# The mixer's statements in another order on TensorE, VectorE and ScalarE

## The chip, the cores and the metric

The kernel runs on one core of a Trainium2 chip. The metric is the device time of one execution in microseconds (us); the time given is the median of several runs. All times below are in us from the start of the span of the profiled execution. TensorE is called PE in the rows, VectorE DVE, ScalarE ACT, GpSimd POOL and SyncE SP.

## The reference

Two transformer blocks run one after the other over 256 tokens of width 1024, all in float32. The order of the stages is: a layer of differential attention and pooling (`L0`), a feed-forward layer with a short convolution (`F0`), a layer of sliding-window attention (`L1`), a feed-forward layer (`F1`), and the second block: a feed-forward layer (`F2`), the mixer (`MIX`), a feed-forward layer (`F3`), and a final norm. The change is in the mixer alone:

```python
h = rms_norm_2(x, mix_norm[l])
proj = h @ w_in[l]
a, g, q, k, v, fl = jnp.split(proj, splits, axis=-1)
y_conv = conv_module(a, g, conv_w[l], conv_b[l], conv_ln_g[l], conv_ln_b[l])
y_attn = forgetting_attention(q.reshape(heads), k.reshape(heads), v.reshape(heads),
                              fl + forget_b[l].astype(fl.dtype))
y = jnp.concatenate([rms_norm_2(y_conv, out_norm_conv[l]),
                     rms_norm_2(y_attn, out_norm_attn[l])], axis=-1)
x = x + y @ w_out[l]
```

`conv_module` multiplies `a` by `sigmoid(g)`, convolves each of 512 channels over 31 tokens, normalises over the channels and applies `silu`. `forgetting_attention` is causal softmax attention with 8 heads of 64, whose scores get the difference of a running sum of `log_sigmoid(fl)`.

## The kernel before

**Numbers.** Every float32 factor of a large product is split into two parts, `hi` (rounded) and `lo` (the rest). A product is three matmuls (hi by hi, hi by lo, lo by hi) into one PSUM bank. Weights come in 168 chunks of 128 x 2048 in the order of use. SyncE loads chunk i into `raw`, ScalarE makes its high half (`high(i)`, line 1024), VectorE its low half (`low(i)`, line 1557), and TensorE uses it. There are three `raw` buffers and four slots of halves: the load of chunk i waits for `low(i - 3)`, and `high(i)` for the use of the chunk four places before it.

**The mixer's chunks.** `c0` is 120. Chunks 120 to 123 hold `a` and `g` for channel tiles 1, 2, 0, 3; 124 holds `fl`; 125, 126, 127 and 129 hold `q` and `k` of two heads each; 128 and 130 hold `v`; 131 to 134 are the rows of `w_out`; 135 on belongs to `F3`.

**What sets the order.** Each engine runs its statements in the order in which the function `mix` of its block writes them, and semaphores hold a statement until its inputs are there. An engine does nothing behind a statement that waits. The order is written out by hand in three lists, on TensorE (`mix` from line 828), ScalarE (from 1346) and VectorE (from 1932). GpSimd's list is short: the 31 steps of tile 0 of the convolution, with the four pairs of `factors` between them, then steps 20 to 30 of tile 3.

**The convolution.** Tiles 1 and 2 are done on VectorE, by `tap(i, j)`, which adds step j to a sum in PSUM. Tile 3's steps 0 to 19 are done on VectorE by `early(j)`, which adds in SBUF (tile `Y`, line 1563), reading two tiles of SBUF. Tile 0 and the rest of tile 3 are shared: ScalarE makes `products(i, a, b)` (line 1366) and GpSimd adds them to `Y` (line 2238). At most four products are ahead of GpSimd's adds. `gates(i)` takes `a` and `g` of tile i out of PSUM, `sigmoid(i)` and `glu(i)` finish the input.

**Attention.** `forget_sum`, `forget_log`, `forget_scan`, `forget_copy` and `forget_parts` make the running sum, on VectorE and ScalarE in turn. From it GpSimd's `factors(i)` make the tiles `LR` (lines 2315 and 2316), which `score(i)` needs besides `q` and `k` from `take_q(i)`. For each pair of heads i, `score(i)` on TensorE is followed by `bias_in(i)` on VectorE, which adds the mask and takes the maxima of the rows (line 1688: four main instructions, and four that read a maximum out), `exps(i)` on ScalarE (line 1158), `inverse(i)` on VectorE, `probs(i)` on ScalarE (line 1375), `turn(i)` on TensorE (six transposes, lines 582 and 586), `turned(i)` on ScalarE (the copies into `PT`), `value(i)` on TensorE and `out(i)` on ScalarE. `score(i)` waits for `bias_in(i - 1)`. All four `value(i)` use bank 7, so `value(i)` waits for `out(i - 1)`.

**The tail.** The norm of the attention needs four `att_sum(i)`, and the layer norm of the convolution four `conv_sum` (with `ones`), `center`, `conv_square` and `var_sum`; then `att_factor`, `conv_factor`, `spread`, `conv_silu`, `square`, `square_sum`. The last steps make `Mhi` and `Mlo` (`att_high`, `att_low`, `conv_high`, `conv_low`), the input of `w_out`. `rows(n, j)` multiplies chunk 131 + n by tiles 2j and 2j + 1; tiles 4 to 7 are attention.

The value that waits for the bank reads in the code:

```python
def value(i):
    pe.wait_ge(s_pta, 8 + i + 1)
    pe.wait_ge(s_ptb2, i + 1)
    pe.wait_ge(s_vt, 3 + i // 2 + 1)
    if i == 0:
        pe.wait_ge(s_rcol, 2)
    else:
        pe.wait_ge(s_o2, i)
    values(i % 2, 7, lambda m: 128 * i + 64 * m)
```

## Time and profile before

| | us |
|---|---|
| median of 3 runs | 1039.95 (1039.61 to 1040.26) |
| profiled execution, its time | 1040.13 |
| profiled execution, its span | 1038.3 |
| TensorE busy | 1011.9 (97% of the span) |
| VectorE, ScalarE, GpSimd busy | 748.1, 626.0, 357.1 |
| mixer on TensorE, first chunk to the start of `rows(3)` | about 734 to 840 |

The span is what the profiler saw of the engines; the execution's own time is 1.8 us longer. A timeline gives for each instruction, or for several alike in a row, the start, the time until the last one ends, and in brackets how long the engine had stood idle and what released it. Matmuls overlap, so their lengths add up to more than the time that they take; the distance of two starts tells more.

### The profile page before, as it was taken

What the parts mean: (1) busy time and instruction counts of PE and PEld (TensorE: products, weight loads), DVE (VectorE), ACT (ScalarE), POOL (GpSimd) and SP (SyncE); (2) the same over time, 40 slices, a digit from 0 to 9 for tenths busy, and PEclk for the clock granted to TensorE, in tenths of its full rate; (3) what the DMA queues carried; (4) which work ended last, traced back from release to release, by engine and by line L of the source; (5) the groups of instructions that cost most, each with busy time, mean ns of one, the idle gap of its engine ahead of it and who ended that gap; (6) DMA issues with size and microseconds to landing.
All of it is one profiled execution on the core that took longest, in us unless ns stands there. A gap on an engine that the chain in (4) does not pass through costs nothing.

```text
span 1038.3 us, 15900 instructions
## 1 busy us (share of the span) xinstructions
PE 1011.9 (97%) x6476; PEld 905.9 (87%) x6476; DVE 748.1 (72%) x1009; ACT 626.0 (60%) x880; POOL 357.1 (34%) x189
## 2 busy tenths in 40 slices
PE   7999999999998899999999999999999899999997
PEld 7889988888987798888888888888999698888885
DVE  5886999874587789988548666645799687666532
ACT  6776677663467477867427545444679866455531
POOL 1062176630100026665102555510176323554300
PEclk9999999999999999999999999999999899999999
DMA  9533565646341436555553755555342157555441
GB/s 351 216 126 124 225 267 193 207 139 255 130 162 41 143 122 234 212 203 203 185 185 128 255 180 203 189 181 217 128 158 98 58 182 268 171 198 203 129 155 40
DMA packets 27144, 183.45 MB, mean 177 GB/s; under 512 B 3009, under 2 KB 3137, under 8 KB 5825
## 3 DMA queue, kind: packets, MB, share of 16 engines
q1 hardware_dynamic: 26496, 181.40, 49.2%
q8 instruction: 51, 0.84, 0.3%
q10 hardware_dynamic: 576, 1.05, 0.3%
q14 instruction: 21, 0.16, 0.0%
HBM read 181.39 MB, written 1.05 MB: 176 GB/s over the span
## 4 chain that ended last, share of the span: by engine, by line
PE 83%; DVE 10%; ACT 4%; issue 1%; DMA 1%; SPq 0%; DVEq 0%; ACTq 0%
PE psum L329 82%; DVE wlo L1557 3%; ACT whi L1024 1%; DVE Pb L1688 1%; DVE psum L1563 1%; ACT Pb L1158 1%; DVE bias L1563 1%; DVE Y L1563 1%; DMA gain_x<-in_x 1%; DVE Pb L1560 1%; DVE QK L1563 1%; DVE G L1557 0%; DVE Cb L1563 0%; DVE st L1560 0%; DVE QR L1557 0%
## 5 line engine op out<-in xcount | busy, mean ns | idle before, releaser
L329 PE MATMUL psum<-G,whi 128*128 128x512 f32 (+1 forms) x1856 | 550.5, 358 | 7.9 <-DVE wlo L1557 7.9
L1557 DVE TENSOR_TENSOR wlo<-raw,whi 128x2048 fp32r<-128x2048 f32 (+1 forms) x170 | 388.6, 2301 | 178.7 <-ACT whi L1024 178.7
L329 PE MATMUL psum<-G,wlo 128*128 128x256 f32 x1568 | 441.9, 282 | 0.0
L1024 ACT ACTIVATE whi<-raw 128x2048 fp32r<-128x2048 f32 (+1 forms) x170 | 315.9, 1869 | 153.7 <-PE psum L329 138.3
L329 PEld LDWEIGHTS psum<-G,whi 128*128 128x128 f32 x1856 | 329.5, 189 | 61.7 <-DVE G L1563 6.5
L329 PEld LDWEIGHTS psum<-G,wlo 128*128 128x128 f32 x1568 | 296.7, 189 | 0.1
L329 PE MATMUL psum<-A,whi 128*128 128x512 f32 (+1 forms) x784 | 228.6, 354 | 0.0
L2238 POOL TENSOR_TENSOR A<-Ab,A 128x512 fp32r<-128x512 f32 x44 | 141.9, 3225 | 130.6 <-ACT A L1024 130.6
L329 PE MATMUL psum<-A,wlo 128*128 128x256 f32 x656 | 184.7, 282 | 0.0
L329 PEld LDWEIGHTS psum<-A,whi 128*128 128x128 f32 x784 | 138.3, 188 | 20.9
L2238 POOL TENSOR_TENSOR Ab<-Cb 128x512 f32<-128x512 f32 x44 | 113.2, 2573 | 107.0 <-ACT Cb L1067 106.4
L329 PEld LDWEIGHTS psum<-A,wlo 128*128 128x128 f32 x656 | 123.8, 189 | 0.0
L2238 POOL TENSOR_TENSOR acc<-sq 128x512 f32<-128x512 f32 x7 | 9.6, 1371 | 305.3 <-ACT sq L1046 292.4
L1563 DVE SCALAR_TENSOR_TENSOR Cb<-Hb,par,Cb 128x256 f32<-128x256 f32 x176 | 83.7, 535 | 0.7
L329 PE MATMUL psum<-whi,A 128*128 128x512 f32 x176 | 55.8, 396 | 0.0
L1122 ACT ACTIVATE Cb<-Hb,par 128x256 f32<-128x256 f32 x88 | 45.7, 591 | 16.6 <-DVE Hb L1557 16.6
L329 PE MATMUL psum<-Mhi,whi 128*128 128x256 f32 x192 | 55.0, 286 | 0.0
L1024 ACT ACTIVATE Cb<-psum 128x512 f32<-128x512 f32 x44 | 25.7, 589 | 48.5 <-PE psum L329 48.5
L329 PE MATMUL psum<-Mhi,wlo 128*128 128x256 f32 x192 | 53.7, 280 | 0.0
L329 PE MATMUL psum<-Mlo,whi 128*128 128x256 f32 x192 | 53.6, 279 | 0.0
L1557 DVE TENSOR_TENSOR Cb<-psum,Cb 128x512 f32<-128x512 f32 x44 | 29.8, 684 | 23.0 <-ACT Cb L1024 23.0
L2238 POOL TENSOR_TENSOR Y<-Y,Ob 128x256 f32<-128x256 f32 x41 | 35.1, 857 | 15.4 <-DVE Y L1563 10.1
(192 smaller groups left out, 1041.0 us busy)
## 6 DMA issues: line engine op xcount, KB each, us to landing
raw<-in_wst SPq DMA_DIRECT2D x165, 1024.0 KB, 5.0
bias<-in_bias_c SPq DMA_DIRECT2D x1, 2048.0 KB, 9.7
raw<-in_wst SPq DMA_DIRECT2D x3, 512.0 KB, 8.0
raw<-in_wst ACTq DMA_DIRECT2D x4, 256.0 KB, 6.5
out<-bias SPq DMA_DIRECT2D x4, 256.0 KB, 2.1
gain_x<-in_x SPq DMA_DIRECT2D x3, 256.0 KB, 6.7
bias<-in_bias_a SPq DMA_DIRECT2D x1, 512.0 KB, 7.8
bias<-in_invcnt SPq DMA_DIRECT2D x1, 512.0 KB, 8.0
```

Of the source, the lines that this page charges most:

```text
L329: return pe.matmul(o, a, b, start=start, stop=stop, skip_group_check=True)
L1024: return act.activation(o, i, ACT.Copy)
L1122: act.activation(Cb[:, p % 2, e, :], Hb[:, p % 2, e, 2:S + 2], ACT.Identity, scale=col(f"conv{conv}", 2 * 44 + ch), bias=col(f"convb{conv} ...
L1158: last = act.activation(Pb[:, e, m, c0:c1], Pb[:, e, m, c0:c1], ACT.Exp, bias=st[:, e, 4 + k_:5 + k_], accum_out=st[:, e, 8 + k_:9 + k_])
L1557: return dve.tensor_tensor(o, a, b, op)
L1560: return dve.tensor_scalar(o, a, s1, None, op)
L1563: return dve.scalar_tensor_tensor(o, a, s, b, op0, op1)
L1688: dve.tensor_tensor_reduce(Pb[:, e, m, c0:c1], bank[banks[m]][:, c0:c1], bias_of(m)[:, S - nk:S], 1.0, init_of(m), ALU.add, ALU.max, st[:, ...
L2238: return pool.tensor_tensor(o, a, b, op)
```

## The change

Nothing is computed otherwise, and no instruction is added or removed. In the three hand-written lists of the mixer the same statements stand in another order. GpSimd's list and SyncE's loads are as they were. The places that matter below:

On TensorE, from `score(3)` on (`score(3)` reads `QK` and `LR`, `turn` is lines 582 and 586, `value` reads `PT,Vt`, `conv_sum` reads `Y,cst`). The kernel before:

```order
4525 L329 MATMUL psum<-PT,Vt 64x128 [waits s_vt,s_rcol,s_ptb_mix,s_pta]
4526 L329 MATMUL psum<-PT,Vt 64x128 x5
4527 L329 MATMUL psum<-Y,cst 128x256 [waits s_vt,s_tapp]
4528 L582 MATMUL psum<-cst,Pb 128x128 [waits s_pta,s_prob_mix]
4529 L582 MATMUL psum<-cst,Pb 128x128 x3
4530 L586 MATMUL psum<-cst,Pb 128x128 [waits s_ptb_mix]
4531 L586 MATMUL psum<-cst,Pb 128x128
4532 L329 MATMUL psum<-PT,Vt 64x128 [waits s_vt,s_o2,s_ptb_mix,s_pta]
4533 L329 MATMUL psum<-PT,Vt 64x128 x5
```

The changed kernel, at the same place:

```order
4525 L329 MATMUL psum<-PT,Vt 64x128 [waits s_vt,s_rcol,s_ptb_mix,s_pta]
4526 L329 MATMUL psum<-PT,Vt 64x128 x5
4527 L329 MATMUL psum<-Y,cst 128x256 [waits s_vt,s_tapp]
4528 L329 MATMUL psum<-PT,Vt 64x128 [waits s_vt,s_o2,s_ptb_mix,s_pta]
4529 L329 MATMUL psum<-PT,Vt 64x128 x5
4530 L582 MATMUL psum<-cst,Pb 128x128 [waits s_pta,s_prob_mix]
4531 L582 MATMUL psum<-cst,Pb 128x128 x3
4532 L586 MATMUL psum<-cst,Pb 128x128 [waits s_ptb_mix]
4533 L586 MATMUL psum<-cst,Pb 128x128
```

`value(1)` now stands ahead of `turn(2)`; `turn(1)` has left the stretch for a place ahead of chunk 130.

On VectorE, from `take_q(3)` (two instructions into `QK`) to `bias_in(3)` (lines 1688); `Y<-UP,par,Y` is `early`, `psum<-UP,par,psum` is `tap`, `wlo<-raw,whi` a low half. The kernel before:

```order
492 L1563 SCALAR_TENSOR_TENSOR QK<-psum,R 128x256
493 L1557 TENSOR_TENSOR QK<-psum,R 128x256
494 L1563 SCALAR_TENSOR_TENSOR psum<-UP,par,psum 128x256 x2
495 L1563 SCALAR_TENSOR_TENSOR Y<-UP,par,Y 128x256
496 L1563 SCALAR_TENSOR_TENSOR psum<-UP,par,psum 128x256
497 L2035 RECIPROCAL st<-st 128x4
498 L1563 SCALAR_TENSOR_TENSOR psum<-UP,par,psum 128x256
499 L1563 SCALAR_TENSOR_TENSOR Y<-UP,par,Y 128x256 x3
500 L1557 TENSOR_TENSOR wlo<-raw,whi 128x2048
501 L1563 SCALAR_TENSOR_TENSOR Y<-UP,par,Y 128x256 x2
502 L1688 ISA Pb,st<-psum,cst 128x128
```

The changed kernel:

```order
500 L1563 SCALAR_TENSOR_TENSOR QK<-psum,R 128x256
501 L1557 TENSOR_TENSOR QK<-psum,R 128x256
502 L1563 SCALAR_TENSOR_TENSOR Y<-UP,par,Y 128x256
503 L1563 SCALAR_TENSOR_TENSOR psum<-UP,par,psum 128x256
504 L1563 SCALAR_TENSOR_TENSOR Y<-UP,par,Y 128x256
505 L1563 SCALAR_TENSOR_TENSOR psum<-UP,par,psum 128x256
506 L1563 SCALAR_TENSOR_TENSOR Y<-UP,par,Y 128x256
507 L1563 SCALAR_TENSOR_TENSOR psum<-UP,par,psum 128x256 x2
508 L1563 SCALAR_TENSOR_TENSOR Y<-UP,par,Y 128x256 x2
509 L1688 ISA Pb,st<-psum,cst 128x128
```

The low half (of chunk 131) has left the stretch for a place behind `tap(2, 26)`, and the steps `early(15)` to `early(19)`, which stood behind `bias_in(3)`, stand ahead of it. Five taps went the other way.

On ScalarE, from `forget_copy` (into `LR`) on, one piece of the difference; `whi<-raw` is a high half, `Ob<-UP,par` a product:

```order
 L1366 ACTIVATE Ob<-UP,par 128x256 [waits s_tapp,s_up30,s_glu]
 L1366 ACTIVATE Ob<-UP,par 128x256 [waits s_tapp]
+L1024 ACTIVATE whi<-raw 128x2048 [waits s_used,s_raw2]
+L1024 ACTIVATE whi<-raw 128x2048 [waits s_used,s_raw0]
 L1024 ACTIVATE LR<-T 128x256 [waits s_cum1]
-L1024 ACTIVATE whi<-raw 128x2048 [waits s_used,s_raw0]
```

The high halves of 128 and 129 now stand ahead of the copy; the one of 128 stood further ahead, that of 129 behind it.

The diff, cut to the statements that are spoken of:

```diff
@@ TensorE @@
                 score(1)
                 pe.wait_ge(s_qk, 8 + 2)
                 tokens_first(0, c0 + 8)
-                turn(0)
                 score(2)
                 pe.wait_ge(s_qk, 8 + 3)
                 half(1, c0 + 9, 0)
+                turn(0)
                 half(1, c0 + 9, 1)
+                turn(1)
                 pe.wait_ge(s_vt, 4)
                 tokens_first(0, c0 + 10)
                 score(3)
-                turn(1)
                 value(0)
                 conv_sum(0, 0)
+                value(1)
                 turn(2)
-                value(1)
                 turn(3)
-                conv_sum(1, 1)
                 value(2)
                 att_sum(0)
                 att_sum(1)
+                conv_sum(1, 1)
+                value(3)
                 conv_sum(2, 2)
-                value(3)
                 conv_sum(3, 3)
...
@@ ScalarE @@
                 forget_log()
                 products(0, 12, 14)
+                high(c0 + 8)
+                high(c0 + 9)
                 forget_copy()
...
                 act.wait_ge(s_used, USED[MIX_CHUNK["v0"]])
                 take_v(3, 0, 0)
+                exps(u0 + 2, 2)
+                turned(0)
                 products(0, 25, 28)
                 products(0, 28, 30)
...
                 take_v(4, 1, 0)
-                probs(2)
-                turned(1)
+                products(3, 23, 25)
                 exps(u0 + 3, 0)
                 out(0)
+                products(3, 25, 27)
                 probs(3)
...
                 att_high(0)
                 att_high(1)
+                high(c0 + 13)
                 conv_factor(0, 0)
                 conv_silu(0)
                 conv_silu(1)
+                conv_silu(2)
                 att_high(2)
-                high(c0 + 14)
-                conv_silu(2)
                 conv_silu(3)
+                att_high(3)
...
@@ VectorE @@
                 low(c0 + 3)
+                gates(1)
                 low(c0 + 4)
-                gates(1)
                 glu(1)
...
+                low(c0 + 6)
                 tap(2, 0)
                 gates(0)
-                low(c0 + 6)
+                low(c0 + 7)
                 glu(0)
-                low(c0 + 7)
...
                 forget_scan()
-                early(1)
+                low(c0 + 8)
                 forget_parts()
...
+                early(18)
+                early(19)
+                bias_in(3)
                 tap(2, 20)
...
-                low(c0 + 11)
...
                 tap(2, 26)
+                low(c0 + 11)
                 tap(1, 30)
```

## Rows read from the trace of the kernel before

**Rows 1.** the page: busy time of TensorE, and the chain that ended last, by engine

```profile
PE 1011.9 (97%) x6476; PEld 905.9 (87%) x6476; DVE 748.1 (72%) x1009; ACT 626.0 (60%) x880; POOL 357.1 (34%) x189
...
PE 83%; DVE 10%; ACT 4%; issue 1%; DMA 1%; SPq 0%; DVEq 0%; ACTq 0%
```

**Rows 2.** windows of 20 us: length, busy time of PE, PEld, DVE, ACT, POOL, clock, DMA, GB/s

```profile
790.00:810.00 20.00, 16.60 (x142) 15.35 (x141) 19.72 (x57) 19.11 (x54) 8.29 (x12) 0.96 0.31 106
```

**Rows 3.** TensorE's timeline, scores and turn(0): start, us, instruction, [idle before <-releaser]

```profile
774.88 0.48 PE L329 MATMUL psum<-QK 64*128 64x128 f32 x2
...
779.58 0.46 PE L329 MATMUL psum<-QK 64*128 64x128 f32 x2 [0.23 <-DVE st L1688]
...
787.50 0.48 PE L329 MATMUL psum<-QK 64*128 64x128 f32 x2
```

**Rows 4.** TensorE's timeline from score(3)'s end to rows(0)

```profile
801.86 0.66 PE L582 MATMUL psum<-cst,Pb 128*128 128x128 f32 x4
...
806.95 1.12 PE L329 MATMUL psum<-PT,Vt 128*64 128x128 f32 x12 [1.86 <-ACT T L1393]
809.61 1.09 PE L582 MATMUL psum<-cst,Pb 128*128 128x128 f32 x4 [1.54 <-ACT PT L1024]
...
811.90 2.03 PE L329 MATMUL psum<-PT,Vt 128*64 128x128 f32 x12
...
817.06 0.70 PE L329 MATMUL psum<-Y,cst 128*128 128x256 f32 x2
...
819.94 1.56 PE L329 MATMUL psum<-UP,cst 128*128 128x256 f32 x6 [0.52 <-ACT UP L1419]
821.37 0.36 PE L329 MATMUL psum<-Mhi,whi 128*128 128x256 f32 x1
```

**Rows 5.** windows of 2 us of TensorE alone: length, busy time, granted clock, DMA share, GB/s

```profile
808.00:810.00 2.00, 0.46 (x3) 0.59 0.00 0
810.00:812.00 2.00, 2.00 (x9) 0.50 0.01 4
```

**Rows 6.** VectorE's timeline from chunk 131's low half to the last tap

```profile
799.86 2.28 DVE L1557 TENSOR_TENSOR wlo<-raw,whi 128x2048 fp32r<-128x2048 f32 x1
...
802.98 0.28 DVE L1688 CUSTOM_DVE_ANT_0 Pb<-psum,cst 128x128 f32<-128x128 f32 x1
...
806.77 3.22 DVE L1563 SCALAR_TENSOR_TENSOR psum<-UP,par,psum 128x256 f32<-128x256 f32 x8
...
811.86 0.48 DVE L1563 SCALAR_TENSOR_TENSOR Y<-UP,par,psum 128x256 f32<-128x256 f32 x1
```

**Rows 7.** the early steps by tile (ns min/median/max), one of them, and GpSimd's timeline

```profile
L1563 DVE SCALAR_TENSOR_TENSOR Y<-UP,par,Y x19: 455/484/1035, 770.8 to 806.4; 128x256 f32<-128x256 f32 x19
...
794.39 1.03 DVE L1563 SCALAR_TENSOR_TENSOR Y<-UP,par,Y 128x256 f32<-128x256 f32 x1
...
781.13 2.67 POOL L2315 TENSOR_SCALAR LR<-T,cst 128x256 fp32r<-128x256 f32 x1
...
791.75 5.16 POOL L2238 TENSOR_TENSOR Y<-Y,Ob 128x256 f32<-128x256 f32 x6 [0.34 <-ACT Ob L1366]
```

**Rows 8.** timelines of VectorE (the scan) and GpSimd (the scores' factors)

```profile
769.79 1.04 DVE L1984 TENSOR_TENSOR_SCAN T<-T 128x256 f32<-128x256 f32 x1
...
772.61 0.72 POOL L2315 TENSOR_SCALAR LR<-T,cst 128x256 fp32r<-128x256 f32 x1 [1.24 <-DVE T L1563]
```

**Rows 9.** ScalarE's timeline: exps(3)

```profile
804.41 0.40 ACT L1158 ACTIVATE Pb<-Pb,st 128x128 f32<-128x128 f32 x1 [0.89 <-DVE st L1560]
```

**Rows 10.** timelines behind the tail: ScalarE, VectorE, TensorE

```profile
821.54 0.48 ACT L1431 ACTIVATE Rt<-psum,eps 128x256 f32<-128x256 f32 x1 [0.43 <-PE psum L329]
...
825.09 1.90 ACT L1024 ACTIVATE whi<-raw 128x2048 fp32r<-128x2048 f32 x1
...
839.48 0.76 DVE L1557 TENSOR_TENSOR Mlo<-Y,Mhi 128x256 fp32r<-128x256 f32 x2
...
840.39 0.36 PE L329 MATMUL psum<-Mhi,whi 128*128 128x256 f32 x1
```

134 lines of the change are left out of this document (63 added, 71 removed).

## The prediction

> **What bounds the kernel now.** The first view to read is the page. TensorE is busy for 97% of the span and holds 83% of the chain that ended last [rows 1], so time is saved only where TensorE waits or runs at a lower clock. The second is the table of windows, for the stage that the change touches: between 790 and 810 VectorE is the fuller engine, with 19.7 of 20 us busy, and TensorE drops to 16.6 [rows 2]. The third is TensorE's timeline there. The reader sees one short wait at `score(1)` (0.23 us), and then three in the tail between `score(3)` and `rows(0)`: 1.86 us before `value(1)`, 1.54 us before `turn(3)`, 0.52 us before the second pair of `var_sum` [rows 3, 4]. The windows show a granted clock of 0.59 of full at 808 to 810 and of 0.50 at 810 to 812, the lower of the two levels, 1.2 GHz [rows 5]; by the lengths of the matmuls it lasts until `value(3)`, some 6 us. `value` takes 2.0 us there and 1.1 us elsewhere [rows 4]. So waits (4.2 us) and the lower clock (about 2.5 us, below) are all that an order can win: no instruction is added or removed, 6476 matmuls stay.
>
> **The start of the stage.** `gates(1)` goes ahead of the low half of chunk 124, `gates(0)` behind that of 126. The first adds of GpSimd then start some 2 us later but no longer beside a low half, and one such meeting stretched a 0.55 us operation to 2.67 us [rows 7]; I count this as even. The costly move is another one. ScalarE now makes the high halves of 128 and 129 (1.81 us each, start to start, from a row of 1.90 [rows 10]) ahead of `forget_copy`, and VectorE makes the low half of 128 (2.20 us [rows 6]) ahead of `forget_parts`. Before, the factors of the scores begin at 772.61 on GpSimd and take 1.25 us for the first pair (0.72 of it the first factor [rows 8]). `forget_scan`, whose scan ended at 770.83 [rows 8], stays where it was, since the three steps put ahead of it pay for the low half that leaves; with its end near 770.9, the low half is done at 773.1, `forget_parts` (0.85) at 774.0. The first pair is ready at 775.3. `score(0)` stood at 774.9 [rows 3] and now waits 0.4 to 0.5 us. Against that, `bias_in(0)` comes 0.4 us earlier, so the 0.23 us at `score(1)` goes. Net +0.1 to +0.3 on TensorE.
>
> **TensorE's middle.** `turn(1)`, 0.80 us [rows 4], goes ahead of chunk 130, and `turn(0)` behind `score(2)`. This moves work and removes none: `score(3)` ends at 801.86 + 0.8 = 802.6, and the tail has 0.8 less to do. But the tail waits anyway, so this buys nothing by itself. `score(2)`, which ended at 788.9 (start 787.50 [rows 3], 1.4 us long), ends at 788.2.
>
> **VectorE up to the last maxima.** This is the term that decides. Before, `bias_in(3)` starts at 802.98 [rows 6] and its maxima are ready 1.3 us later. Now `bias_in(2)` follows `score(2)`: 788.3, done at 789.6. Between it and `bias_in(3)` stand twelve PSUM taps (8 in 3.13 us, 0.39 each [rows 6]: 4.7 us), `take_q(3)` and `inverse(2)` (0.75) and twelve `early` steps, but no longer the low half of 131 (2.20 us). At 0.40 us for an `early`, VectorE would be through at 799.9 and wait for `score(3)` until 802.0. That is the gain that the order holds: 1.0 us at `bias_in(3)`.
>
> An `early` does not always take 0.40 us. The nineteen that add in SBUF last 0.455 to 1.035 us in the trace, with a median of 0.484 [rows 7]; the long ones, as the one of 1.03 us at 794.39, are those beside the adds of GpSimd, which in the run of before are over at 796.9 (both [rows 7]). So an `early` beside GpSimd costs 0 to 0.58 us more; I take 0.40, as most rows there are nearer to the long end. Before, five stood beside them; now it is all up to `early(17)`, since GpSimd finishes its 31 adds near 801. Ten of the twelve at 0.80 and two at 0.45 make 8.9 us: 789.6 + 4.7 + 0.75 + 8.9 = 804.0. GpSimd pauses for some 1.5 us near 794, because the products 25 to 29 now stand behind `turned(0)` on ScalarE; this frees one or two, hence 803.6. `bias_in(3)` is then 0.6 us later than before, not 1.0 earlier.
>
> A rule of the Trainium skill bears on this. In SBUF — State Buffer, Who interferes with whom, a VectorE instruction with two SBUF inputs and a GpSimd instruction that reads SBUF exclude one another, and the later one is blocked for the whole of the other. The rows agree, 1.035 us against 0.455 for the same shape. By that rule the stretch ends at 803.6 or later, without it at 802.0.
>
> **ScalarE to the tail.** ScalarE's queue now has the product (3, 24) ahead of `exps(3)`. It waits for GpSimd's add (3, 20), and that for `early(19)`: 803.6 + 0.1 + 0.85 (add) + 0.45 (product) = 805.0; the maxima are ready at 804.9. `exps(3)` starts at 805.0 instead of 804.41 [rows 9]. `value(1)` shares bank 7 and waits for `out(0)`, right behind `exps(3)`: it came 2.54 us after the start of `exps(3)`, so at 807.5 instead of 806.95. Now `turn(2)` stands behind `value(1)`, so its copy `turned(2)`, which released `turn(3)` before [rows 4], can't start before 807.5 + 1.1 + 0.8 = 809.4; ScalarE itself arrives after two products and `probs(3)` at 809.5. `turn(3)` goes from 809.61 to 809.9: **+0.3**.
>
> **The tail.** From `turn(3)` to the end of `conv_sum(3, 3)` TensorE has 8.0 us without a gap, 809.61 to 817.6 [rows 4], and the same statements stand there in another order. TensorE's wait before `value(1)` grows from 1.9 to 3.2 us (804.3 to 807.5), so I expect the clock to fall again, and the 8.0 us to stay. VectorE's last tap, at 811.86 [rows 6], comes at 804.9 + 18 x 0.39 + 0.5 + 2.2 = 814.6, since the low half of 131 now stands here; `conv_sum(2, 2)` needs it at 816.8. GpSimd's last add is at about 815.7, `conv_sum(3, 3)` at 817.3. Both are covered by 1.6 us or more; at the full clock this cover is gone. Then come the four `center` and `var_sum`: `rows(0)` at 821.4 + 0.3 = 821.7.
>
> **Behind the tail.** The high half of 133 (1.8 us) now stands between `att_high(1)` and `conv_factor(0, 0)`. ScalarE had 0.43 us idle there [rows 10], so the factor comes 1.4 us later. `high(134)` no longer stands in the middle of the `conv_silu`, which gives 1.8 back, but VectorE now holds two `att_low` among the squares. By my count the last square is 0.4 us later, and `rows(1)` with it: **+0.4**. The last tile, `conv_low(3)`, ended at 840.24 with `rows(3)` at 840.39 [rows 10]; now it is due at 840.5 to 841 and `rows(3)` at 841.1, so the cover stays a few tenths. TensorE has no wait behind it to the end, so all is carried through.
>
> **Sum.** 0.3 (up to `turn(3)`, in which the start of the stage is contained) + 0.4 = +0.7 us on the profiled run's 1040.13, which is 0.18 above the median of the runs: **1040.8 us**.
>
> **Rivals.**
> 1. The clock stays up, or GpSimd is out of VectorE's way. For it: `value(1)` and two turns now run in one piece, with a wait of only 0.7 us behind. Against it: the wait ahead of them is the longest of the stage. At the full clock the four slow statements give back 0.5 + 0.45 + 0.9 + 0.7 = 2.5 us, but the last tap (814.6) and GpSimd's last add (815.7) hold `conv_sum(3, 3)` until 816.2: -1.4, with the +0.4 behind it 1039.1. With `bias_in(3)` at 802.0 as well, the last tap comes at 813, value and sums move 0.6 to 0.8 more, 1038.4; if the high half of 133 costs nothing either, 1037.8.
> 2. Slower: `early` steps beside GpSimd, ahead of `bias_in(3)`. Fourteen of them (6 to 19) stand between `inverse(1)` and it. I put their surcharge at 0.40 for ten; each tenth more on all is 1.4 us, and there is no cover, as TensorE waits on this chain alone. At the longest row, 0.58 on every one, `bias_in(3)` starts 3 us later, and with a wait of over 5 us the clock comes back later: 1043.5 to 1044. It decides from a mean surcharge of 0.5 on.
> 3. The order does nothing: one wait is traded for another of its size. This is what my sum says, in effect.
>
> **How the numbers follow.** The forecast, within 1.5 us of the sum, has 0.45. Rival 1 has 0.28, of which 0.18 end more than 0.2% faster. Rival 2 has 0.27, of which 0.25 are more than 0.2% slower. 0.2% is 2.1 us, about what a measurement of this kernel can tell from no change. So faster 0.18, same 0.57, slower 0.25. The range reaches from rival 1 to the middle of rival 2: 1037.9 to 1043.3.
>
> **What would show it.** In the profile of the changed kernel: the wait before `score(0)` about 0.4 us, for GpSimd's `LR`; the `early` rows at a median of 0.7 to 0.9; `bias_in(3)` starting at 803 to 804, and not right behind `score(3)`; a wait of about 3 us before `value(1)`, released by `out(0)`; the clock at half after it; `rows(1)` 8.0 us behind `rows(0)` instead of 7.6. The prediction is wrong if `bias_in(3)` starts at 802, if the clock stays at full, or if TensorE waits at `turn(1)` for `turned(0)`, where I have it fit by 0.1 us.

## The result and the profile after

| | kernel before | changed kernel |
|---|---|---|
| median of 20 runs each | 1039.76 us (1039.3 to 1040.26) | 1038.53 us (1037.20 to 1038.83) |
| profiled execution, its own time | 1040.13 us | 1037.42 us |
| its span | 1038.3 us | 1035.6 us |
| granted clock, mean of the span | 0.996 | 0.999 |

The ratio is 0.9985, with a 95% interval of 0.9979 to 0.9991: the change saves 1.2 us, 0.15%. The forecast was 1040.8: 2.3 us too high, and on the wrong side of the kernel before. The time lies in the range and within the 0.2% that were called "same".

The twenty times of the changed kernel lie in two groups with nothing between them: 8 from 1037.20 to 1037.55 with a granted clock of 0.999, and 12 from 1038.37 to 1038.83 with 0.997 to 0.998. The profiled execution, read below, is of the first group. Ahead of the stage, where nothing is changed, it is already 0.3 us earlier than the one of before; what follows accounts for some 2.4 us.

The page first. TensorE has 2.5 us less busy time than in [rows 1], with the same 6476 matmuls, so some of them ran at another clock, and GpSimd's additions have come into the chain that ended last, with 1%:

```profile
PE 1009.4 (97%) x6476; PEld 903.7 (87%) x6476; DVE 748.0 (72%) x1009; ACT 626.2 (60%) x880; POOL 354.2 (34%) x189
...
PE 82%; DVE 8%; ACT 6%; issue 2%; POOL 1%; DMA 1%; SPq 0%; DVEq 0%; POOLq 0%; ACTq 0%
```

TensorE's timeline, to be laid beside [rows 3] and [rows 4]. The rows are `score(0)`, `score(3)`, `value(0)`, `conv_sum(0,0)`, `value(1)`, `turn(2)`, `turn(3)`, `value(2)`, `conv_sum(2,2)`, `conv_sum(3,3)`, the second `var_sum` and `rows(0)`:

```profile
774.75 0.46 PE L329 MATMUL psum<-QK 64*128 64x128 f32 x2
...
800.66 0.49 PE L329 MATMUL psum<-QK 64*128 64x128 f32 x2
...
802.07 1.15 PE L329 MATMUL psum<-PT,Vt 128*64 128x128 f32 x12
803.14 0.70 PE L329 MATMUL psum<-Y,cst 128*128 128x256 f32 x2
806.19 1.12 PE L329 MATMUL psum<-PT,Vt 128*64 128x128 f32 x12 [2.35 <-ACT T L1393]
807.24 0.66 PE L582 MATMUL psum<-cst,Pb 128*128 128x128 f32 x4
...
808.86 0.63 PE L582 MATMUL psum<-cst,Pb 128*128 128x128 f32 x4 [0.74 <-ACT PT L1024]
...
809.66 1.11 PE L329 MATMUL psum<-PT,Vt 128*64 128x128 f32 x12
...
813.45 0.70 PE L329 MATMUL psum<-Y,cst 128*128 128x256 f32 x2
814.30 0.70 PE L329 MATMUL psum<-Y,cst 128*128 128x256 f32 x2 [0.15 <-POOL Y L2238]
...
817.18 1.56 PE L329 MATMUL psum<-UP,cst 128*128 128x256 f32 x6 [0.52 <-ACT UP L1419]
818.60 0.35 PE L329 MATMUL psum<-Mhi,whi 128*128 128x256 f32 x1
```

Three things are to be seen. `score(0)` and `score(1)` wait for nothing. The tail has a longer wait before `value(1)` (2.35 us for 1.86) and a shorter one before `turn(3)` (0.74 for 1.54). And `value(2)` takes 1.11 us where it took 2.03. From `turn(3)` to `conv_sum(3,3)` it is now 5.44 us (814.30 - 808.86), where it was 7.45 (817.06 - 809.61 in [rows 4]). The windows of TensorE say the same; compare [rows 5]:

```profile
804.00:806.00 2.00, 0.00 (x0) 1.00 0.00 0
...
808.00:810.00 2.00, 1.25 (x12) 1.00 0.00 0
810.00:812.00 2.00, 2.00 (x17) 1.00 0.01 4
```

TensorE does nothing at all from 804 to 806 and the clock does not fall in this execution.

VectorE's timeline, beside [rows 6]: two `early` steps end the work ahead of the maxima, then it waits 1.61 us for `score(3)`; then the maxima, eight taps, the low half of 131 in its new place, and the last tap:

```profile
799.35 0.99 DVE L1563 SCALAR_TENSOR_TENSOR Y<-UP,par,Y 128x256 f32<-128x256 f32 x2
801.95 0.29 DVE L1688 CUSTOM_DVE_ANT_0 Pb<-psum,cst 128x128 f32<-128x128 f32 x1 [1.61 <-PE psum L329]
...
805.64 3.20 DVE L1563 SCALAR_TENSOR_TENSOR psum<-UP,par,psum 128x256 f32<-128x256 f32 x8
808.75 2.28 DVE L1557 TENSOR_TENSOR wlo<-raw,whi 128x2048 fp32r<-128x2048 f32 x1
...
812.91 0.48 DVE L1563 SCALAR_TENSOR_TENSOR Y<-UP,par,psum 128x256 f32<-128x256 f32 x1
```

The `early` steps of the stage by tile, beside the first of [rows 7]; their median is 0.485 us, not 0.7 to 0.9:

```profile
L1563 DVE SCALAR_TENSOR_TENSOR Y<-UP,par,Y x14: 472/485/787, 786.5 to 799.9; 128x256 f32<-128x256 f32 x14
```

From the timelines, the longest of them between the last two groups of maxima, the five additions of GpSimd that it falls among, and the first of these alone:

```profile
796.08 0.79 DVE L1563 SCALAR_TENSOR_TENSOR Y<-UP,par,Y 128x256 f32<-128x256 f32 x1
...
794.68 4.57 POOL L2238 TENSOR_TENSOR Y<-Y,Ob 128x256 f32<-128x256 f32 x5 [1.98 <-ACT Ob L1366]
...
794.68 1.02 POOL L2238 TENSOR_TENSOR Y<-Y,Ob 128x256 f32<-128x256 f32 x1 [1.98 <-ACT Ob L1366]
```

ScalarE's `exps(3)` and GpSimd's last four additions of tile 3, which end at 814.25:

```profile
803.65 0.40 ACT L1158 ACTIVATE Pb<-Pb,st 128x128 f32<-128x128 f32 x1 [0.35 <-DVE st L1560]
...
810.87 3.38 POOL L2238 TENSOR_TENSOR Y<-Y,Ob 128x256 f32<-128x256 f32 x4 [2.73 <-ACT Ob L1366]
```

Before, GpSimd stood idle for 10 us until `early(19)` and then made all eleven additions of tile 3 in one piece, up to 816.41. The trace of the kernel before, GpSimd's timeline:

```profile
806.99 9.42 POOL L2238 TENSOR_TENSOR Y<-Y,Ob 128x256 f32<-128x256 f32 x11 [10.08 <-DVE Y L1563]
```

That row was not among those that I had drawn on: it ends 0.65 us ahead of `conv_sum(3,3)`, so a second chain was nearly as late as TensorE's own.

### The profile page after: what moved, and what is told of

Read it like the earlier page. It is cut to its first block, busy times and chain, and to the rows that moved or that the text cites. A ratio compares the mean times of both kernels' runs of the same rounds, so it can differ in the third digit from the quotient of the medians.

```text
span 1035.6 us, 15900 instructions
## 1 busy us (share of the span) xinstructions
PE 1009.4 (97%) x6476; PEld 903.7 (87%) x6476; DVE 748.0 (72%) x1009; ACT 626.2 (60%) x880; POOL 354.2 (34%) x189
## 4 chain that ended last, share of the span: by engine, by line
PE 82%; DVE 8%; ACT 6%; issue 2%; POOL 1%; DMA 1%; SPq 0%; DVEq 0%; POOLq 0%; ACTq 0%
PE psum L329 82%; DVE wlo L1557 2%; ACT whi L1024 1%; POOL Y L2238 1%; ACT Pb L1158 1%; DVE bias L1563 1%; DVE Pb L1688 1%; DVE Pb L1560 1%; DMA gain_x<-in_x 1%; DVE QK L1563 0%; DVE QR L1557 0%; DVE G L1557 0%; DVE Cb L1563 0%; ACT Ob L1366 0%; ACT PT L1024 0%
## 5 line engine op out<-in xcount | busy, mean ns | idle before, releaser
L329 PEld LDWEIGHTS psum<-whi,A 128*128 128x128 f32 x176 | 33.1, 188 | 8.0
```

The source lines that it names most:

```text
L329: return pe.matmul(o, a, b, start=start, stop=stop, skip_group_check=True)
```

## The experiments

Each ratio is against the kernel before, timed beside it. The experiments were timed in four groups; the medians of the kernel before in them were 1039.81, 1039.54, 1039.89 and 1039.67, so medians of different groups compare within some 0.3 us. Diffs are cut to the lines that matter; an ellipsis marks a cut.

**1. TensorE's list apart from the other two.** The changed kernel with TensorE's list as before:

```diff
...
-                turn(1)
                 pe.wait_ge(s_vt, 4)
                 tokens_first(0, c0 + 10)
                 score(3)
+                turn(1)
                 value(0)
                 conv_sum(0, 0)
-                value(1)
                 turn(2)
+                value(1)
...
```

> TensorE's list of the kernel before, VectorE's and ScalarE's of the changed one. Theory C (the gain is VectorE's: bias_in(3) right behind score(3)): score(3) ends 0.8 us earlier without turn(1) ahead of it, bias_in(3) starts near 801.2, but ScalarE's turned(1) then waits for turn(1) until about 802 and holds exps(3) back to about 805: 1038.5 to 1039.8. Rival D (the gain is that of TensorE's order): all of the gain goes, 1039.8 or more.

Measured: 1044.59 us, 1.0045 [1.0031, 1.0058]. It lies on rival D's side, but neither theory had its size: six us slower than the changed kernel. TensorE waits for the factors of the scores (1.6 us), for `take_v` (1.28), for VectorE's taps (1.12), besides the two known waits, and the clock is at half from 810 to about 820. The first four of its waits in the stage (total, times, longest):

```profile
PE psum L329 <- ACT T L1393: 1.7, 1, 1.7
PE psum L329 <- POOL LR L2316: 1.6, 1, 1.6
PE psum L329 <- ACT Vt L1165: 1.3, 1, 1.3
PE psum L329 <- DVE Y L1563: 1.1, 1, 1.1
```

and one of the windows of TensorE:

```profile
814.00:816.00 2.00, 1.21 (x3) 0.50 0.42 78
```

The reverse, the kernel before with TensorE's list of the changed kernel alone:

```diff
...
+                turn(1)
                 pe.wait_ge(s_vt, 4)
                 tokens_first(0, c0 + 10)
                 score(3)
-                turn(1)
...
```

> TensorE's list of the changed kernel, VectorE's and ScalarE's of the kernel before. Theory C: turn(1), now ahead of chunk 130 at about 794.2, waits for turned(0), which ScalarE makes at 799.7 in its old list: some 5.5 us of wait on TensorE, of which 1 to 2 us come back in the tail: 1043 to 1045. Rival D: TensorE's order is worth something by itself, 1039 or less.

Measured: 1046.83 us, 1.0067 [1.0054, 1.0081]. The wait stands where it was expected, at `turn(1)`, but it is longer, and the time is 2 us above what I gave:

```profile
800.61 1.09 PE L582 MATMUL psum<-cst,Pb 128*128 128x128 f32 x4 [5.64 <-ACT PT L1024]
```

So the 1.2 us are not a sum of parts. TensorE's list without the other two, and the other two without it, each cost 5 to 7 us. VectorE's and ScalarE's lists were not tried apart from each other.

**2. Is the upper group of times the clock?** The changed kernel with 17 matmuls into a bank that nobody reads, in TensorE's pause before `value(1)`:

```diff
                 conv_sum(0, 0)
+                fill(17)
                 value(1)
```

> The changed kernel with 17 matmuls of 256 columns into the unused bank 0, in TensorE's wait ahead of value(1) (2.35 us; 17 x 0.118 = 2.0 us). Their result is overwritten. Theory A (the two groups of times of the changed kernel, 1037.2 to 1037.6 and 1038.4 to 1038.8, are executions in which TensorE's clock stays up or falls in the tail): the filling keeps the clock up, all executions lie in one group at 1037.2 to 1037.6, granted clock 0.999. Rival B (the groups come from something else): still two groups, median 1037.9 to 1038.7.

Measured: 1037.43 us (1037.19 to 1038.11), 0.9978 [0.9969, 0.9987]. No instruction of the stage starts earlier than in the profile of the changed kernel (`value(1)` 806.25, `turn(3)` 808.91), and the median is 1.1 us lower: 8 of 11 runs are at 1037.2 to 1037.5 and none above 1038.11. So theory A holds for the upper group from 1038.4 on. It does not hold to the letter: three runs lie apart at 1037.98 to 1038.11, and no trace shows why. In this execution the pause does no harm by its length, only by what the clock can do behind it.

```profile
803.57 2.38 PE L329 MATMUL psum<-G 128*128 128x256 f32 x17
806.25 1.11 PE L329 MATMUL psum<-PT,Vt 128*64 128x128 f32 x12 [0.30 <-ACT T L1398]
```

Whether two waits of middling length do it as well as one long and one short:

```diff
-                value(1)
                 turn(2)
+                value(1)
                 turn(3)
```

> The changed kernel with turn(2) ahead of value(1) on TensorE again. ScalarE's turned(2) does not start earlier for it, so no statement of the tail should start earlier or later but turn(2). Theory A (the length and place of TensorE's waits decide on the clock): the two waits are then 1.7 and 1.6 us, as in the kernel before, the clock falls in all executions, and all lie in the upper group, 1038.4 to 1038.9. Rival B: two groups as in the changed kernel, median 1037.9 to 1038.6.

Measured: 1038.25 us (1037.49 to 1039.78), 0.9989 [0.9980, 0.9998]: a spread from the lower group to above the upper one, where theory A expected one upper group. The median is rival B's. The waits were 1.69 and 1.55 us, nearly those of [rows 4], and yet the clock stayed up in the profiled execution. So the lengths of the waits alone do not decide it.

And `out(0)`, which releases `value(1)`, ahead of `exps(3)`:

```diff
+                out(0)
                 exps(u0 + 3, 0)
-                out(0)
```

> The changed kernel with out(0) ahead of exps(3) on ScalarE. value(1) then starts near 803.8 instead of 806.2. Theory E (behind that wait the last tap of VectorE, at 813.4, and GpSimd's last add set the end of the tail): conv_sum(3, 3) only 0.2 to 0.4 us earlier, the clock stays up in all executions, 1037.0 to 1037.4 in one group. Rival F (the wait ahead of value(1) sets the end of the tail): 1.5 to 2.4 us earlier than the changed kernel, 1035.5 to 1036.

Measured: 1038.05 us (1037.80 to 1038.44), 0.9983 [0.9975, 0.9992], a miss: it is above both expectations, which had the clock up. The wait before `value(1)` shrinks to 0.21 us and turns up again before `turn(3)`, whose start gains only 0.54 us; this time the clock fell behind it, as the window of TensorE below the two rows of its timeline shows:

```profile
803.92 1.11 PE L329 MATMUL psum<-PT,Vt 128*64 128x128 f32 x12 [0.21 <-ACT T L1393]
...
808.32 0.63 PE L582 MATMUL psum<-cst,Pb 128*128 128x128 f32 x4 [2.48 <-ACT PT L1024]
```

```profile
810.00:812.00 2.00, 2.00 (x8) 0.50 0.01 4
```

**3. What held the tail of the kernel before?** The same filling there, 13 and 10 matmuls in its two pauses:

```diff
                 turn(2)
+                fill(13)
                 value(1)
+                fill(10)
                 turn(3)
```

> The kernel before with matmuls of 256 columns into the unused bank 0 in TensorE's two waits of the tail: 13 ahead of value(1) (1.86 us) and 10 ahead of turn(3) (1.54 us). Their result is overwritten. Theory A (the lower clock is a part of the difference): the clock stays up, 0.999; turn(3) starts where it did, and the four statements behind it take 2.5 us less, of which 1 to 2 us reach the end: 1037.8 to 1038.8. Rival G (the clock costs next to nothing here, since copies, taps and adds set the pace): 1039.3 to 1039.8.

Measured: 1039.78 us, 1.0004 [0.9995, 1.0013]. A miss: the clock is up (0.999) and nothing is won. `conv_sum(3,3)` starts only 0.45 us earlier than in [rows 4], since it now waits for GpSimd's eleven additions:

```profile
816.61 0.70 PE L329 MATMUL psum<-Y,cst 128*128 128x256 f32 x2 [1.51 <-POOL Y L2244]
```

To test that, the same kernel without the last three of them:

```diff
+                        if i == 3 and j >= 28:
+                            pool.wait_ge(s_tapp, POOL_TAPS[i, j] - 1)
+                            pool.memset(bias[:, 0:64], 0.0).then_inc(s_tapp, 1)
+                            continue
                         TT(Y[:, i, :], Y[:, i, :], PR[:, (PRODUCTS[i, j] - 1) % 4, :], ALU.add).then_inc(s_tapp, 1)
```

> The kernel before with 23 dummy matmuls in TensorE's two pauses (that alone: 1039.78, no gain, conv_sum(3,3) waiting 1.51 us for GpSimd), and GpSimd's last three adds of tile 3 left out (28 to 30; a memset of 64 columns stands in their place, so the output of that tile lacks three taps). Theory G: in the kernel before GpSimd's chain, eleven adds from 806.99 to 816.41 behind early(19), sets conv_sum(3,3) nearly together with TensorE's own at half clock; with both shortened the sum starts at 815.1 to 815.3, 1.3 to 1.5 earlier: 1038.2 to 1038.6. Rival: VectorE's taps or ScalarE's queue is next within 0.5: 1039.2 to 1039.6.

Measured: 1038.13 us, 0.9986 [0.9977, 0.9995], 0.07 us below the expected range. The wait is gone, and the sum starts at 814.5 (in this execution the stage itself begins some 0.5 us earlier than in the one with the filling alone). In the kernel before, the half clock and GpSimd's chain were two causes side by side, and to remove the half clock alone bought nothing. To shorten GpSimd's chain alone was not tried; in [rows 4] TensorE does not wait for it.

The kernel before shows the same without any filling. Of its 33 executions timed beside this run, nine had a granted clock of 0.999, as the filled ones have, and they took 1039.51 to 1039.94 us, with the median of all 33.

**4. The low half of 131.** The changed kernel with this one statement of VectorE back in its old place:

```diff
                 inverse(2)
+                low(c0 + 11)
                 early(13)
...
                 tap(2, 26)
-                low(c0 + 11)
```

> The changed kernel with one statement put back: VectorE makes the low half of chunk 131 ahead of early(13) again, and so ahead of bias_in(3). Theory C (VectorE has 1.6 us in hand ahead of bias_in(3)): of 2.2 us 0.6 show, bias_in(3) starts at 802.5, exps(3) 0.5 to 0.6 later; the last tap comes 1.6 us earlier, which GpSimd's last add makes worth 0.1: 1038.9 to 1039.3 median. Rival H (my prediction's surcharge on the early steps, so nothing in hand): bias_in(3) starts 2.2 us later, 1040 or more.

Measured: 1040.17 us, 1.0003 [0.9994, 1.0012]. All the gain is gone, and more than I had given to it. `exps(3)` is 1.26 us later (804.91), and the clock is at half from 807 to 813 (TensorE's timeline, and one of its windows):

```profile
807.45 2.00 PE L329 MATMUL psum<-PT,Vt 128*64 128x128 f32 x12 [3.02 <-ACT T L1393]
```

```profile
808.00:810.00 2.00, 2.00 (x14) 0.50 0.00 0
```

The same with 22 filling matmuls in that pause separates order from clock:

```diff
                 conv_sum(0, 0)
+                fill(22)
                 value(1)
```

> The changed kernel with the low half of 131 back ahead of early(13), and 22 matmuls into a bank that nobody reads in the pause before value(1). With the low half back alone the time was 1040.17, 1.6 over the changed kernel, with half the clock from 807 to 813. Theory: of this only 1.26 is the order (exps(3) at 804.9 instead of 803.65), the rest the clock: at the full clock conv_sum(3,3) at 815.4, 1038.6 to 1038.9, 1.2 to 1.4 over the changed kernel with dummies (1037.43). Rival (as with dummies in the kernel before): another chain, GpSimd's last adds or VectorE's taps, holds the sum: 1039.5 to 1040.2.

Measured: 1038.71 us, 0.9991 [0.9982, 1.0000], as expected. By the medians, 1.3 us of the statement's price are order (1038.71 against 1037.43, both with filled pauses) and 1.5 are clock (1040.17 against 1038.71).

The opposite test, the kernel before with only this statement moved:

```diff
                 early(12)
-                low(c0 + 11)
                 early(13)
...
                 tap(2, 26)
+                low(c0 + 11)
                 tap(1, 30)
```

> The kernel before with one statement moved: VectorE makes the low half of 131 behind tap(2,26), not ahead of early(13). Theory: VectorE is then ready for bias_in(3) 2.2 us earlier and starts it when score(3) and turn(1) on TensorE let it, at 801.9 instead of 802.98; exps(3), value(1) and turn(3) follow by 1.1, early(19) and with it GpSimd's eleven adds of tile 3 as well (816.4 to 815.3), the last tap comes 1.1 later at 813.0. conv_sum(3,3) at 815.9 or, at full clock, 815.4 instead of 817.06: 1038.3 to 1038.7. So one statement of the change would bring nearly all of its gain. Rival: the gain needs TensorE's and ScalarE's new lists too; then within 0.3 of the kernel before.

Measured: 1041.58 us (1040.52 to 1042.28), 1.0013 [1.0004, 1.0022]. A miss by 3 us, and the most instructive run. `bias_in(3)` did come earlier (802.24) and `turn(3)` too, at 809.10. But in its new place the low half falls among GpSimd's additions. GpSimd's timeline, the whole row and then the one addition beside the low half, and VectorE's row of it:

```profile
806.47 11.29 POOL L2238 TENSOR_TENSOR Y<-Y,Ob 128x256 f32<-128x256 f32 x11 [9.09 <-DVE Y L1563]
...
809.97 2.59 POOL L2238 TENSOR_TENSOR Y<-Y,Ob 128x256 f32<-128x256 f32 x1
...
809.39 2.58 DVE L1557 TENSOR_TENSOR wlo<-raw,whi 128x2048 fp32r<-128x2048 f32 x1
```

The eleven take 11.29 us for 9.42, and one of them 2.59 for 0.73. `tap(1,30)` stands behind the low half too, so `conv_sum(1,1)` waits 2.48 us for VectorE, and the clock falls. In the changed kernel the same low half runs from 808.75 to 811.03, where GpSimd has no product to add until 810.87. In the kernel before, this place is a bad one; which part of the rest of the change makes it good, ScalarE's order of the products or the earlier `early(19)`, was not tried.

**5. The `early` steps beside GpSimd.** The changed kernel with GpSimd's additions 16 to 30 of tile 0 left out (a memset stands in the place of each):

```diff
+                        if i == 0 and j >= 16:
+                            pool.wait_ge(s_tapp, POOL_TAPS[i, j] - 1)
+                            pool.memset(bias[:, 0:512], 0.0).then_inc(s_tapp, 1)
+                            continue
```

> The changed kernel without GpSimd's adds 16 to 30 of the convolution's tile 0: each is a memset of a scratch tile, about as long, which reads no SBUF, so this part of the sum is left out. Theory I (an early step is held only by a GpSimd instruction that reads SBUF): all early steps from 787 to 800 take 0.47 to 0.49 us, those beside memsets too; VectorE is ready for bias_in(3) 0.9 us earlier, near 799.4, and waits for score(3); the time stays, 1037.2 to 1038.8. Rival J (any GpSimd work beside it stretches an early): rows of 0.57 to 0.85 remain.

Measured: 1038.05 us (1037.33 to 1039.48), 0.9986 [0.9976, 0.9996]. None of the `early` steps is long any more (567 ns at most), and VectorE waits longer for `score(3)` instead (the steps by tile, then the maxima in VectorE's timeline):

```profile
L1563 DVE SCALAR_TENSOR_TENSOR Y<-UP,par,Y x14: 477/479/567, 786.8 to 799.7; 128x256 f32<-128x256 f32 x14
```

```profile
802.58 0.29 DVE L1688 CUSTOM_DVE_ANT_0 Pb<-psum,cst 128x128 f32<-128x128 f32 x1 [2.44 <-PE psum L329]
```

What is left of the surcharge lies in VectorE's slack.

The profiled execution of this run took 1039.18 us and is one in which the clock fell, behind a wait of 2.50 us. TensorE's timeline at `value(1)` and `conv_sum(3,3)`, and one of its windows:

```profile
806.97 1.85 PE L329 MATMUL psum<-PT,Vt 128*64 128x128 f32 x12 [2.50 <-ACT T L1393]
...
816.05 0.70 PE L329 MATMUL psum<-Y,cst 128*128 128x256 f32 x2 [0.24 <-POOL Y L2238]
```

```profile
808.00:810.00 2.00, 2.00 (x12) 0.50 0.00 0
```

Its lists are those of the changed kernel. From `value(1)` to `conv_sum(3,3)` it takes 9.08 us, and the changed kernel with its clock up 8.11 (806.19 to 814.30). So a fall of the clock costs some 1.0 us here, about the distance of the two groups of times of the changed kernel.

VectorE's slack isn't free for `early` steps, though. `early(18)` and `early(19)` behind `bias_in(3)`:

```diff
-                early(18)
-                early(19)
                 bias_in(3)
+                early(18)
+                early(19)
```

> The changed kernel with early(18) and early(19) behind bias_in(3) instead of ahead of it. bias_in(3) starts no earlier for it (it waits 1.6 us for score(3) anyway). Theory Q (ScalarE's queue): GpSimd's add (3,20) waits for early(19), which now ends at 804.2 instead of 800.3; the products (3,23) and (3,24), ahead of exps(3) in ScalarE's queue, wait for that add: exps(3) at 805.6 to 806.0 instead of 803.65, value(1) at about 808.3, clock at half, conv_sum(3,3) 2.5 to 3 later: 1039.8 to 1040.8. Rival: the adds have slack, exps(3) stays within 0.4 of 803.65 and the time within 0.4 of the changed kernel.

Measured: 1041.26 us (1040.03 to 1041.58), 1.0010 [1.0001, 1.0019], by theory Q, and somewhat more than it gave. GpSimd waits for `early(19)`, the product (3,24) for GpSimd's addition, `exps(3)` in ScalarE's queue for the product, and `value(1)` for `out(0)` behind it:

```profile
804.89 5.92 POOL L2238 TENSOR_TENSOR Y<-Y,Ob 128x256 f32<-128x256 f32 x7 [3.74 <-DVE Y L1563]
...
805.64 0.51 ACT L1366 ACTIVATE Ob<-UP,par 128x256 f32<-128x256 f32 x1 [2.25 <-POOL Y L2238]
...
808.58 2.00 PE L329 MATMUL psum<-PT,Vt 128*64 128x128 f32 x12 [4.25 <-ACT T L1393]
```

**6. A version that beats both.** The first attempt brings `turn(3)` forward and moves the low half behind the last tap:

```diff
+                out(0)
                 exps(u0 + 3, 0)
-                out(0)
-                products(3, 25, 27)
+                products(3, 25, 26)
                 probs(3)
                 turned(2)
+                products(3, 26, 28)
                 out(1)
                 turned(3)
-                products(3, 27, 28)
...
                 turn(2)
+                fill(15)
                 turn(3)
...
                 tap(2, 26)
-                low(c0 + 11)
...
                 tap(2, 30)
+                low(c0 + 11)
                 center(0)
```

> The changed kernel with four more edits: out(0) ahead of exps(3); the products 25 to 28 of tile 3 and turned(2) in another order on ScalarE (25 behind exps(3), turned(2) right behind probs(3), then 26 and 27, ahead of turned(3)); the low half of 131 behind the last tap; 15 matmuls into a bank that nobody reads in TensorE's pause ahead of turn(3). Theory: in the changed kernel three chains end within 0.2 us of each other at conv_sum(3,3), TensorE's own from turn(3), GpSimd's last add and VectorE's last tap; all three move: turn(3) 808.9 to 807.9, GpSimd's last add 814.2 to 813.1, last tap 812.9 to 810.8. So conv_sum(3,3) at 813.2 to 813.4, rows(0) 0.9 to 1.1 earlier, no half clock: 1036.3 to 1036.6. Rival: the low half of 131 behind the last tap holds the four center steps back (it ends at 813.0, beside the sum) or the tail behind conv_sum(3,3) is set by ScalarE's queue: then no more than 0.3 is won over the changed kernel with dummies alone (1037.4), 1037.1 to 1037.4.

Measured: 1038.48 us, 0.9986 [0.9977, 0.9994]. A miss. `turn(3)` came at 807.99 and the last tap at 810.77, as expected; the clock stayed up; but one of GpSimd's last three additions stood beside the low half, and the sum waited for it:

```profile
811.17 2.38 DVE L1562 TENSOR_TENSOR wlo<-raw,whi 128x2048 fp32r<-128x2048 f32 x1
...
811.55 2.59 POOL L2243 TENSOR_TENSOR Y<-Y,Ob 128x256 f32<-128x256 f32 x1
...
815.05 0.70 PE L329 MATMUL psum<-Y,cst 128*128 128x256 f32 x2 [1.15 <-POOL Y L2243]
```

The same without the line `fill(15)`:

> The same without the 15 dummy matmuls. TensorE then pauses 2 us ahead of turn(3). Theory that the low clock behind a pause costs only what is on TensorE's own chain: 1.0 to 1.3 us more than with dummies where the clock falls, 1037.4 to 1037.8. Rival, that GpSimd's last add holds the sum as it does in the kernel before: the same as with dummies within 0.4.

Measured: 1038.78 us (1038.12 to 1039.77), 0.9989 [0.9980, 0.9998]. The clock fell (0.53 of full at 812 to 814), and that cost 0.3 us. GpSimd's additions end at 815.48 here and TensorE reaches the sum at about 815.8, so nearly all that the fall cost was time in which TensorE would have waited for them; the rival was right, as in the kernel before.

The swap of `out(0)` with the pause ahead of `turn(3)` filled, and the low half where the changed kernel has it:

```diff
+                out(0)
                 exps(u0 + 3, 0)
-                out(0)
...
                 turn(2)
+                fill(19)
                 turn(3)
```

> The changed kernel with out(0) ahead of exps(3) and 19 matmuls into a bank that nobody reads in the pause that this opens ahead of turn(3) (2.48 us). Theory: with that swap alone turn(3) came 0.5 us earlier, but at half the clock; at the full clock conv_sum(3,3) is at 813.9 (GpSimd's last four adds, partly beside the low half, end at 813.8), 0.4 earlier than in the changed kernel with its pause before value(1) filled: 1036.9 to 1037.3. Rival: the clock falls in spite of the dummies, or their own time delays turn(3): 1037.6 to 1038.2.

Measured: 1037.73 us (1037.42 to 1038.18), 0.9981 [0.9972, 0.9990]: the rival's time, but not by what the rival names. The clock stayed up, and `turn(3)` starts 6.39 us behind `value(0)` (808.49 and 802.10), as without the filling (808.32 and 801.94: 6.38). The sum came right behind GpSimd, whose last four additions, partly beside the low half, took 3.89 us for 3.38 and ended at 814.4; it started at 814.46.

Last, the low half at a time when GpSimd has nothing to add:

```diff
+                out(0)
                 exps(u0 + 3, 0)
-                out(0)
-                products(3, 25, 27)
+                products(3, 25, 26)
                 probs(3)
                 turned(2)
                 out(1)
+                products(3, 26, 28)
                 turned(3)
-                products(3, 27, 28)
...
                 turn(2)
+                fill(15)
                 turn(3)
...
                 tap(1, 27)
+                low(c0 + 11)
...
                 tap(2, 26)
-                low(c0 + 11)
```

> The changed kernel with out(0) ahead of exps(3), ScalarE's products 25 to 27 of tile 3 regrouped (25 behind exps(3), 26 and 27 behind out(1)), 15 matmuls into a bank that nobody reads ahead of turn(3), and the low half of 131 behind tap(1,27), from 806.9 to 809.1, where GpSimd has no product to add. In the run with that low half behind the last tap, GpSimd's last three adds took 4.33 us instead of 2.5, and conv_sum(3,3) waited 1.15 us for them. Theory B (a low half and a GpSimd add exclude each other, the later one is blocked): now no add is blocked by it, the last add ends at 813.4, turn(3) at 808.0, conv_sum(3,3) at 813.2 to 813.6, 0.8 to 1.0 earlier than in the changed kernel with dummies alone (1037.4): 1036.4 to 1036.8. Rival: the adds are slow there for another reason, GpSimd's last add ends at 814 or later and nothing is won: 1037.2 to 1037.8.

Measured: **1037.24 us** (1036.88 to 1037.60), 0.9977 [0.9968, 0.9986], the lowest median of all; from the changed kernel with its pause filled (1037.43, in another group) it can't be told apart. Theory B holds for the additions: five in 4.22 us, none blocked. The time misses the expected 1036.4 to 1036.8 and is at the edge of the rival's, though GpSimd's last addition ends at 813.55 and not at 814 or later. Other chains are next: ahead of the tail's sums TensorE waits 0.44 us for ScalarE's copy into `PT`, and then 0.19 us for VectorE's last tap, which the low half ahead of it puts at 813.18:

```profile
809.33 4.22 POOL L2243 TENSOR_TENSOR Y<-Y,Ob 128x256 f32<-128x256 f32 x5 [2.33 <-ACT Ob L1371]
...
813.72 1.13 PE L329 MATMUL psum<-Y,cst 128*128 128x256 f32 x4 [0.19 <-DVE Y L1568]
```

## Why the prediction was wrong

**The step that failed is the term for VectorE up to the last maxima**: "Ten of the twelve at 0.80 and two at 0.45", a surcharge of 0.40 us on each `early` step beside GpSimd. The mechanism is there; its size was wrong. Twelve `early` steps stand between `bias_in(2)` and `bias_in(3)`, and in the trace they pay 0.8 us together, not 4. Only five of the twelve are stretched by an addition, by 0.1 to 0.3 us each, and all five ended 0.28 to 0.29 us after the end of the addition beside them; alone a step takes 0.47 to 0.48. So the surcharge is what is left of the addition when the step starts, less 0.2. The longest here, at 796.08, had 0.51 us of an addition before it and took 0.79. Where the step began first, the addition paid: the one at 794.68, 0.05 us behind a step, took 1.02 us for 0.73. The row of 1.03 us from which I argued [rows 7] was one that began just as an addition did (794.40 to 795.13), the dearest meeting in these traces. In the trace of the kernel before, 0.80 is about the mean of the six stretched steps (0.54 to 1.03); I gave it to every step beside GpSimd, as if each would meet an addition near its start. In the trace VectorE is through at 800.3, and `bias_in(3)` starts at 801.95 right behind `score(3)`, against 803.6 forecast. The rule of the Trainium skill (SBUF — State Buffer, Who interferes with whom), that the later instruction is blocked until the other has ended, agrees with these rows up to the 0.2 us: a blocked step ends 0.28 us after the addition, where it takes 0.47 alone. I had priced it as if the other nearly always started at the same moment. It costs little where the other lasts 0.73 us and has mostly run already, and much where it is a low half: 2.59 us for 0.73 in the two runs that put one beside an addition.

**The start of the stage.** Forecast +0.1 to +0.3 with a wait of 0.4 to 0.5 before `score(0)`. There is none. The scan took 0.69 us, not 1.04 as in [rows 8], and the first factor starts at 773.34, so the pair was ready about 774.6. Wrong, by some 0.4 us. The 0.23 us at `score(1)` went, as forecast.

**TensorE's middle.** Right: `turn(1)` did not wait. `score(2)` ended at 787.85 for 788.2 and `score(3)` at 802.07 for 802.6; 0.3 us of this was won ahead of the stage.

**ScalarE to the tail.** The order of releases is as written (`out(0)` releases `value(1)`, `turned(2)` releases `turn(3)`), but each 1.0 to 1.4 us ahead of the forecast times: `exps(3)` 803.65 for 805.0, `value(1)` 806.19 for 807.5, `turn(3)` 808.86 for 809.9. It is the failed term carried on. That `early(19)`, through the product (3,24), reaches `exps(3)` was right, and the run with two `early` steps behind the maxima shows it at its full price.

**The tail.** "I expect the clock to fall again, and the 8.0 us to stay." In the profiled execution it stayed up, and the stretch took 6.0 us (808.86 to 814.83, the start of what follows the sum). By the two groups of times it probably fell in 12 of 20; no profile of the changed kernel from the upper group exists, so this rests on the granted clocks of the runs, on the filling matmuls, with which no run was above 1038.11, and on the profile of the run without additions 16 to 30, whose clock fell at a price of 1.0 us. The forecast had the mechanism (a pause, then the half level), but put 1.9 against 3.2 us of pause, where it was 2.35. The cover was misjudged as well: "Both are covered by 1.6 us or more" for the last tap and GpSimd's last addition. GpSimd's was at 814.25, TensorE waited 0.15 us for it, and in the kernel before the same chain ended 0.65 us ahead of the sum. The working did not ask what bounds the tail of the kernel before if its clock were up.

**Behind the tail.** Forecast +0.4. There was nothing: `rows(0)` is 2.77 us earlier (818.60 against 821.37 [rows 4]), and the squares' sum behind it 2.82 (824.28 against 827.10).

```profile
824.28 2.24 PE L329 MATMUL psum<-UP,cst 128*128 128x256 f32 x8
```

**The sum, as it came out**: before the stage -0.3; up to `turn(3)` -0.45 (808.86 against 809.61, less that 0.3); `turn(3)` to `conv_sum(3,3)` -2.0, by the full clock and by GpSimd's earlier end, both needed; behind it 0. Together -2.75, against -2.71 in the profiled time. The forecast had +0.3, 0 and +0.4 for the last three, so of the 3.4 us by which it missed the profiled execution, 2.0 are the tail; the surcharge is the first step that failed, the tail the largest. The median gains 1.2, because twelve of twenty executions of the changed kernel lie some 1.2 us above the group that the profile is of. With the pauses filled in both kernels, and so at the full clock in both, the new order gains 2.35 us (1039.78 against 1037.43): in one the sum waits for GpSimd until 816.6, in the other GpSimd is done at about 814.3.

**The rivals.** What happened in the profiled execution is rival 1 in its fuller form (clock up and VectorE in time: 1038.4 or 1037.8), at 0.28. The forecast got 0.45 on the long rows of [rows 7]. Two of the three signs named as showing it wrong came: `bias_in(3)` at 802, and the clock at full. That the median, 1038.53, is so near rival 1's 1038.4 is luck: it stands in the group in which, by its granted clock, the clock fell, and rival 1 has it up. The slower rival did not come, but TensorE's list taken apart from the others, either way, is slower than it by far: 1044.59 and 1046.83.

## What to carry to other kernels

Price contention by what is left of the other instruction when yours starts, from pairs of rows with starts and ends, and not by the long rows of a group: here twelve short steps among short additions paid 0.8 us together, while a low half of 2.3 us beside one addition cost it 1.9. Before pricing a lower clock or a wait, ask which other engine's chain ends within its length of the same sum; here two chains ended within 0.65 us, and to cure the clock alone bought nothing. An order of several engines' lists is one change: here its parts, taken singly, cost 5 to 7 us where the whole gains 1.2.

## What the runs showed of the hardware

VectorE's low half of a chunk (2.28 us, two inputs in SBUF) and a GpSimd addition of 128x256 (0.73 us alone) hold each other off. An addition that started 0.4 to 0.6 us after a low half took 2.59 us in both runs and ended 0.58 to 0.59 us after it (813.55 and 814.14; 811.97 and 812.56). An `early` step that started in an addition ended 0.28 to 0.29 us after it (five steps of the changed kernel's profile).

TensorE stood still for 2.35 us in the changed kernel and the granted clock was 1.00 in all windows of the tail behind it in the profiled execution; it fell to 0.50, the 1.2 GHz level, in or behind one wait of 2.50 us (additions 16 to 30 left out), behind one of 2.48 (`out(0)` first), behind one of 2.08 (the first attempt at a better version, unfilled), behind one of 3.02 (the low half of 131 back), behind one of 4.25 (two `early` steps behind the maxima), and in the kernel before in the second of two waits, of 1.86 and 1.54 us; with waits of 1.69 and 1.55 it did not fall in the execution profiled. The length of the last wait does not decide it by itself: 2.35 us stayed up and 2.08 fell. What does was not settled. With matmuls into an unread bank in the pause (10 to 22 of them) the clock was at 1.00 through the tail in all seven runs that had them, and in the changed kernel `value(1)` and `turn(3)` behind them started 0.06 us later at most (806.25 for 806.19, 808.91 for 808.86).
